# A hybrid decoder layer on eight cores: the norm vectors spread by fp32 products with ones, the identity cast on VectorE, the first weight piece ahead, and new instruction orders

### Which function is being tuned?

```python
def rms_norm(x, g):
    return x * rsqrt(mean(x * x, -1) + 1e-6) * g

h = rms_norm(x, norm_g)                    # x: (4096, 1024)
u, q, k, v, g_lr, q_xa, gate = split(h @ w_in)   # 1024, 256, 256, 512, 16, 512, 2048
u = causal_depthwise_conv(u, conv_w, conv_b)     # width 4
y_lru = rg_lru(u, w_a, b_a, w_i, b_i, lam)       # a_t = exp(-8 r softplus(-lam)); h_t = a_t h_{t-1} + bx_t
y_gla = gla(q, k, v, g_lr, w_g2, b_g, norm_gla)  # chunks of 64, 4 heads, state 64 x 128
mem_n = rms_norm(mem, mem_norm_g)                # mem: (256, 1024)
y_xa = cross_attention(q_xa, mem_n @ w_mem_kv)   # 4 heads of 128, 256 memory rows
y = concat(y_lru, y_gla, y_xa) * silu(gate)      # 2048 wide
out = rms_norm(x + y @ w_out, final_norm_g)
```

### What was edited?

- The three norm vectors are one DRAM row of 3072 floats. It goes to one partition (`RW`); six fp32 products of a row of ones with 512 of its columns put it on all partitions in PSUM, and VectorE copies the results to `NGB`, `FGB` and `MGB`. This stands first in TensorE's and VectorE's lists. The three loads of 512 KB go away.
- The identity is loaded in fp32 by SyncE's queue, first, and cast to bf16 by VectorE. The other constants are loaded later, by `cstl`, and their first users wait for them.
- `PV` and the row are loaded on ScalarE's queue.
- In GpSimd's list the first weight piece and `wgll` stand before `wail`; the other pieces have a new order too.
- The lists of all five engines have a new order in the prologue, the loop and the epilogue. The loop has the same steps in another order.

```diff
     wai_d = dram("wai", [128, 2 * 1024])
     pv_d = dram("pvec", [128, NPV])
     wg4_d = dram("wg4", [128, 256])
-    rows_d = dram("rows", [3, 128, D])
+    rows_d = dram("rows", [1, 3 * D])
     cst_d = dram("cst", [128, NCC])
...
+        with contextlib.ExitStack() as ses:
+            IDF = ses.enter_context(nc.sbuf_tensor("IDF", [128, 128], F32))
+            ONF = ses.enter_context(nc.sbuf_tensor("ONF", [1, 128], F32))
+            ses.enter_context(nc.sbuf_tensor("RWPAD", [128, 768], F32))
+            RW = ses.enter_context(nc.sbuf_tensor("RW", [1, 3 * D], F32))
...
-            e.wait_ge(ld_cst, 16)
+            e.wait_ge(ld_rows, 16)
+            e.wait_ge(p_onf, 1)
+            for gi in range(6):
+                b = begin(("gb", gi), RA if gi < 4 else RT)
+                e.matmul(out=PB[b][:, :], lhsT=ONF[:, :], rhs=RW[:, gi * 512:(gi + 1) * 512], start=True, stop=True).then_inc(full[b], 1)
+            e.wait_ge(d_idn, 1)
             e.wait_ge(p_init, 1)
             tr(0, 0)
             tr(0, 1)
             u(0, 0)
+            glr(0)
             u(0, 1)
+            lg(0, 0)
+            lo(0)
+            lg(0, 1)
             u(0, 2)
-            glr(0)
-            lg(0, 0)
-            lg(0, 1)
             u(0, 3)
-            tr(1, 0)
+            lg(0, 2)
+            k(0)
             u(0, 4)
             q(0)
-            lo(0)
+            tr(1, 0)
             u(0, 5)
-            lg(0, 2)
-            k(0)
+            u(0, 6)
             lg(0, 3)
             tr(1, 1)
             lg(0, 4)
-            u(0, 6)
-            glr(1)
-            u(0, 7)
+            g(0, 0)
             lg(0, 5)
+            v(0, 0)
             mtr(0)
             g(0, 1)
+            lg(0, 6)
+            u(0, 7)
...
             for t in range(T0, NT - 1):
                 if 0 <= t - 1 < NT:
-                    u(t - 1, 6)
                     lg(t - 1, 3)
                 if 0 <= t - 2 < NT:
-                    pvm(t - 2, 1)
                     outb(t - 2, 0, 1)
+                if 0 <= t - 1 < NT:
+                    lg(t - 1, 4)
+                if 0 <= t - 2 < NT:
                     outa(t - 2, 1, 0)
                 if 0 <= t - 1 < NT:
-                    sc(t - 1, 0, 1)
-                    lg(t - 1, 4)
-                    u(t - 1, 7)
-                    kv(t - 1)
...
+            e.dma_start(out=PV[:, :], in_=pv_d[:, :]).then_inc(ld_pv, 16)
+            e.dma_start(out=RW[:, :], in_=rows_d[:, :]).then_inc(ld_rows, 16)
             e.wait_ge(ld_pv, 16)
             e.activation(out=TMP[:, 0:8], in_=PV[:, PV_LAM:PV_LAM + 8], func=AF.Exp, scale=-1.0).then_inc(a_lam, 1)
...
+                if t == 0 and j == 0:
+                    e.wait_ge(*released("gb", 1))
                 e.wait_ge(p_rsa, t + 2 if t else j + 1)
                 if t == 1:
...
                 e.wait_ge(p_rso, m + 1)
                 if m == 0:
-                    e.wait_ge(ld_fg, 16)
+                    e.wait_ge(*released("gb", 3))
                 e.scalar_tensor_tensor(out=x[:, :], in0=x[:, :], scalar=RSO[:, m % 4:m % 4 + 1], in1=FGB[:, :], op0=ALU.mult, op1=ALU.mult).then_inc(d_fin, 1)
...
             def cscan(t):
+                if t == 0:
+                    e.wait_ge(ld_cst, 16)
                 e.wait_ge(*released("lo", t))
...
+                if t == 0 and j == 0:
+                    e.wait_ge(ld_cst, 16)
                 e.wait_ge(*filled("att", t, j))
                 if t:
...
             def mxn(mc):
                 e.wait_ge(p_mrs, mc + 1)
-                e.wait_ge(ld_mg, 16)
+                e.wait_ge(*released("gb", 5))
                 e.wait_ge(*filled("tr", 1, mc))
...
+            for gi in range(6):
+                b, _ = slot["gb", gi]
+                e.wait_ge(*filled("gb", gi))
+                e.tensor_copy(out=(NGB, FGB, MGB)[gi // 2][:, gi % 2 * 512:(gi % 2 + 1) * 512], in_=PB[b][:, :]).then_inc(free[b], 1)
+                if gi == 1:
+                    e.wait_ge(ld_idn, 16)
+                    e.tensor_copy(out=CST[:, C_ID:C_ID + 128], in_=IDF[:, :]).then_inc(d_idn, 1)
             e.wait_ge(ld_pv, 16)
             e.tensor_scalar(out=DP[:, 24:26], in0=PV[:, PV_BG:PV_BG + 2], scalar1=-1.0, scalar2=None, op0=ALU.mult)
             e.tensor_scalar(out=DP[:, 0:16], in0=PV[:, PV_BA:PV_BA + 16], scalar1=0.5, scalar2=None, op0=ALU.mult)
             e.wait_ge(a_lam2, 1)
             e.tensor_scalar(out=DP[:, 16:24], in0=TMP[:, 8:16], scalar1=-4.0, scalar2=None, op0=ALU.mult).then_inc(d_const, 1)
-            e.wait_ge(ld_ng, 16)
...
+            def cstl():
+                e.dma_start(out=CST[:, C_ONE:], in_=cst_d[:, C_ONE:]).then_inc(ld_cst, 16)
+
...
+            e.memset(ONF[:, :], 1.0).then_inc(p_onf, 1)
             e.memset(NEGH[:, :], -0.5)
...
             e.memset(SA[1][:, :, :], 0.0)
             e.memset(SBF[0][:, :, :], 0.0)
             e.memset(DEC[1][:, :, :], 1.0).then_inc(p_init, 1)
-            e.dma_start(out=CST[:, :], in_=cst_d[:, :]).then_inc(ld_cst, 16)
             e.wait_ge(p_init, 1)
             e.wait_ge(*x_loaded("A", 0, 0))
-            wail()
             w1l(0)
             wgll()
+            wail()
+            rs0(0)
             w1l(1)
-            rs0(0)
             rs0(1)
+            cast(0, 0)
             w1l(7)
+            cast(0, 1)
+            rsa(1)
+            cstl()
+            cast(0, 2)
+            halo(1)
             w1l(2)
             w1l(6)
-            cast(0, 0)
-            cast(0, 1)
+            rsm(0)
+            w1l(8)
+            cast(0, 3)
+            bx(0, 0)
+            dec(0)
+            cast(0, 4)
             wkvl(0)
-            halo(1)
             wkvl(1)
-            w1l(8)
-            rsa(1)
-            rsm(0)
-            cast(0, 2)
+            bx(0, 1)
+            cast(0, 5)
+            cast(0, 6)
+            rsm(1)
+            y(0, 0)
...
             def mxl(mc):
                 e.dma_start(out=MX[mc][:, :], in_=mem_d[mc * 128:(mc + 1) * 128, :]).then_inc(ld_mx[mc], 16)
 
-            def fgl():
-                e.dma_start(out=FGB[:, :], in_=rows_d[1]).then_inc(ld_fg, 16)
-
-            def mgl():
-                e.dma_start(out=MGB[:, :], in_=rows_d[2]).then_inc(ld_mg, 16)
-
             def w2gl(i):
                 if i == 0:
                     e.wait_ge(d_mhb, 2)
                     e.wait_ge(d_w2g, 1)
                 e.dma_start(out=W2G[:, :, :].rearrange("p c n -> p (c n)"), in_=w2_d[2][:, i * 2048:(i + 1) * 2048]).then_inc(ld_w2g, 16)
 
+            e.dma_start(out=IDF[:, :], in_=cst_d[:, C_ID:C_ID + 128]).then_inc(ld_idn, 16)
             lxa(0, 0)
             lxa(0, 1)
-            e.dma_start(out=PV[:, :], in_=pv_d[:, :]).then_inc(ld_pv, 16)
-            e.dma_start(out=NGB[:, :], in_=rows_d[0]).then_inc(ld_ng, 16)
             lxa(1, 0)
             e.dma_start(out=NX[:, 0, :], in_=wg4_d[:, :]).then_inc(ld_wg, 16)
             lxa(1, 1)
             mxl(0)
             mxl(1)
             lxa(2, 0)
-            fgl()
+            trk(0)
+            lxo(0, 0)
             lxa(2, 1)
-            mgl()
             w2gl(0)
-            trk(0)
             w2gl(1)
             tp(0, 0)
+            trx(2, 0)
+            lxo(0, 1)
+            tp(0, 1)
+            lxa(3, 0)
+            trk(1)
             for t in range(T0, NT - 1):
-                if 0 <= t - 2 < NT:
-                    lxo(t - 2, 0)
-                if 0 <= t + 1 < NT:
-                    lxa(t + 1, 0)
-                if 0 <= t - 2 < NT:
-                    tp(t - 2, 1)
-                if 0 <= t - 1 < NT:
-                    trk(t - 1)
-                if 0 <= t - 2 < NT:
-                    lxo(t - 2, 1)
-                if 0 <= t < NT:
-                    trx(t, 0)
+                if 0 <= t < NT:
...
```

More of the change, by code:

```diff
@@ L450, in pe_program @@
             lg(0, 4)
-            u(0, 6)
-            glr(1)
-            u(0, 7)
+            g(0, 0)
             lg(0, 5)
+            v(0, 0)
             mtr(0)
             g(0, 1)
+            lg(0, 6)
+            u(0, 7)
+            v(0, 1)
+            g(1, 0)
+            glr(1)
+            u(1, 0)
+            u(1, 1)
             mtr(1)
[L458 to L461, removed]
+            lg(0, 7)
             mk(0)
-            lg(0, 6)
+            mk(1)
+            xq(0, 0)
+            kv(0)
             lo(1)
             mv(0)
+            att(0, 0)
             mv(1)
[L467 to L472, removed]
-            xq(0, 1)
-            sc(0, 0, 0)
+            sc(0, 0, 0)
+            xq(0, 1)
+            g(1, 1)
+            sc(0, 0, 1)
+            sc(0, 1, 0)
+            att(0, 1)
+            v(1, 0)
+            o(0, 0)
+            g(0, 4)
+            lg(1, 0)
+            ones(0, 0)
+            g(0, 5)
             u(1, 2)
+            g(0, 2)
+            u(1, 3)
             g(0, 3)
-            sc(0, 0, 1)
-            att(0, 1)
+            g(0, 6)
+            g(0, 7)
             xq(1, 1)
```

(212 more changed lines are left out.)

689 lines of the change are left out of this document (313 added, 376 removed).

### Where does the old version spend its time?

One profiled execution on the slowest core, in us unless ns is written; L12 is line 12 of the kernel. 1 busy time (PEld: TensorE's weight loads), 2 busy tenths in 40 slices (PEclk: granted clock), 3 DMA queues, 4 the chain that ended last, 5 costly groups with the idle time before them and its releaser, 6 DMA issues.

```text
span 966.9 us, 26723 instructions; the slowest of 8 cores (964.0 to 966.9 us)
## 1 busy us (share of the span) xinstructions
PE 868.2 (90%) x7104; PEld 620.5 (64%) x7104; DVE 716.4 (74%) x1389; ACT 788.2 (82%) x1564; POOL 430.0 (44%) x832
## 2 busy tenths in 40 slices
PE   0527699999999999999999999999999999999986
PEld 0324575767677676767676676868676776767652
DVE  1526566787969697887969697887969697978773
ACT  2236388888989899889888899888889898989882
POOL 3301324454645362553546363544546453625461
PEclk9778799999999999999999999999999999999998
DMA  8999572242362605142334414042432424031213
GB/s 191 209 196 194 117 132 71 47 116 68 77 105 68 115 23 123 38 115 67 87 97 78 105 45 121 19 120 62 110 74 77 105 71 112 23 83 56 62 55 99
DMA packets 89918, 90.27 MB, mean 93 GB/s; under 512 B 74160, under 2 KB 74544, under 8 KB 87728
## 3 DMA queue, kind: packets, MB, share of 16 engines
q1 hardware_dynamic: 87328, 73.06, 30.4%
q0 software_dynamic: 2448, 15.50, 9.6%
HBM read 69.44 MB, written 16.78 MB: 89 GB/s over the span
## 4 chain that ended last, share of the span: by engine, by line
PE 55%; ACT 11%; issue 11%; DMA 9%; DVE 9%; POOL 3%; DVEq 0%; POOLq 0%; ACTq 0%; SPq 0%
PE pb L256 21%; PE pb L395 11%; PE pb L383 11%; PE pb L241 7%; DMA MGB<-rows 3%; DVE P L1319 2%; DMA MX<-mem 2%; ACT LM L752 2%; DMA KTM<-KD 2%; ACT JUNK L694 1%; DVE LM L1214 1%; PE pb L250 1%; ACT LU L723 1%; ACT L752 1%; POOL sgl L1670 1%
## 5 line engine op out<-in xcount | busy, mean ns | idle before, releaser
L256 PE MATMUL pb<-ht,W 128*128 128x256 bf16 x3072 | 364.6, 274 | 3.3 <-DVE IU L1206 2.0
L256 PEld LDWEIGHTS pb<-ht,W 128*128 128x128 bf16 x3072 | 298.6, 98 | 56.0 <-issue 9.1
L1192 DVE SCALAR_TENSOR_TENSOR LU<-pb,PV,LU 128x256 f32<-128x256 f32 x384 | 170.0, 476 | 33.5 <-ACT LU L723 18.0
L241 PE MATMUL pb<-ht,W 128*128 128x259 bf16 x1024 | 137.7, 282 | 40.7 <-DVE IU L1206 21.0
L1662 POOL TENSOR_TENSOR LM<-LM,IU 128x256 f32<-128x256 f32 x128 | 87.0, 681 | 155.6 <-ACT LM L757 153.8
L241 PEld LDWEIGHTS pb<-ht,W 128*128 128x128 bf16 x1024 | 99.5, 100 | 66.1 <-issue 48.5
L723 ACT ACTIVATE LU<-pb,PV 128x256 f32<-128x256 f32 x128 | 70.2, 560 | 66.8 <-PE pb L241 65.9
L1668 POOL COPY HST<-LM 128x1 f32<-128x1 f32 x128 | 56.1, 438 | 151.8 <-DVE LM L1214 151.8
L383 PE MATMUL pb<-W,sgl 128*128 128x512 bf16 x512 | 120.5, 379 | 1.6 <-POOL sgl L1670 1.6
L395 PE MATMUL pb<-W,sgx 128*128 128x512 bf16 x512 | 120.6, 379 | 0.0
L1214 DVE TENSOR_TENSOR_SCAN LM<-LA,HST,LM 128x256 f32<-128x256 f32 x128 | 104.3, 817 | 4.2 <-POOL LM L1662 2.2
(11 more groups left out here) (130 smaller groups left out, 1516.6 us busy)
## 6 DMA issues: line engine op xcount, KB each, us to landing
xl<-x SPq DMA_DIRECT2D x64, 512.0 KB, 4.2
out<-xl SPq DMA_DIRECT2D x31, 512.0 KB, 2.7
W<-w POOLq DMA_DIRECT2D x12, 1024.0 KB, 32.4
WKV<-wkv POOLq DMA_DIRECT2D x2, 1024.0 KB, 36.8
W2G<-w SPq DMA_DIRECT2D x2, 1024.0 KB, 13.0
MX<-mem SPq DMA_DIRECT2D x2, 512.0 KB, 22.1
NGB<-rows SPq DMA_DIRECT2D x1, 512.0 KB, 9.3
WAI<-wai POOLq DMA_DIRECT2D x1, 512.0 KB, 11.4
```

The lines of the kernel that those rows point to most:

```text
L241: m = e.matmul(out=PB[b][:, 0:T + 3], lhsT=W1[:, P_L + c // 4, dc, (c % 4) * 128:(c % 4 + 1) * 128], rhs=HT[t % 2][:, dc, HALO - 3:HALO + ...
L256: m = e.matmul(out=PB[b][:, off + i * T:off + (i + 1) * T], lhsT=W1[:, piece, dc, (c0 + i) * 128:(c0 + i + 1) * 128], rhs=HT[t % 2][:, dc, ...
L1192: m = e.scalar_tensor_tensor(out=LU[:, n % 4, :], in0=PB[b][:, kk:kk + T], scalar=pv(PV_CONVW + 4 * c + kk), in1=LU[:, n % 4, :], op0=ALU. ...
```

### How fast was the old version?

| | before |
| --- | --- |
| median of 3 runs | 967.88 us (967.39 to 968.11) |
| profiled execution, own time | 968.41 us |
| its span on core 3, the slowest | 966.9 us |
| TensorE busy in the span | 868.2 us (90%) |
| ScalarE, VectorE, GpSimd busy | 788.2 (82%), 716.4 (74%), 430.0 us (44%) |
| granted TensorE clock, mean of core 3 | 0.974 |

### Did it help?

Change in run time: -0.7%.

| | before | after |
| --- | --- | --- |
| median | 967.88 us | 961.48 us |
| ratio to before, 95% interval | | 0.993 (0.9916 to 0.9943) |
| slowest core of the profiled execution | 966.9 us | 959.9 us |
| TensorE busy on that core | 868.2 us | 875.7 us |
| its mean granted clock | 0.974 | 0.986 |

The change takes 6.4 us off, 0.7%. That is 0.5 us outside the range that was given, and less than half of the 17 us of the sum.

A forecast was written before the change was run, and what follows sets the result against it. The prediction took TensorE to bound the steady part, and the head to be held by the wait ending in MGB's load. It summed 21 + 4 - 2 - 6 = 17 us, loop at zero, to 951 us, range 939 to 961 us.

The forecast's parts named there:

- the sum: Whole kernel: 21 + 4 - 2 - 6 = 17 us expected gain, all from the head, with the loop at zero.
- The wait for MGB: Head, 57 to 78 us: TensorE's 21.0 us wait goes once the three 512 KB loads are taken out.
- less 6 us for weights: Head: part of the 21.0 us becomes waits for weight pieces, so 6 us is taken back.
- 6.2 us on its core: Head: TensorE's wait for the transpose of the keys, 6.2 us, was expected to stay.
- The bytes: Head, DMA engines full to about 97 us: 1.5 MB less, about 8 us; bound by bytes alone, 960 us.
- The first weight piece ahead (4 us): Head: the first projection waits 8.7 us for its weights; 4 us of that counted as gain.
- the products (2 us): Head: six fp32 products and their copies before the first normalization cost 2 us, mostly under the weights' load.
- The loop at zero: Loop: new order gives back at most TensorE's 13.6 us idle time, or costs as much; put at zero.
- The side: Whole kernel: faster than before, chance 0.92; within 0.2% 0.03; slower 0.05.
- the strongest rival: Loop: new order costs 1.5 us in each of 13 iterations, 20 us in all, time 971 us; slower 0.05.

### Why was the prediction wrong?

The main cause: the change took 9.9 us off the head, where 17 us were expected, because the wait of 21 us behind the load of MGB was not worth its length; and its new order made each period of the loop 0.53 us longer (53.71 to 54.24 us), 6.4 us over the twelve periods between the stores of tiles 0 and 12, where zero was expected. The tail gave 4.1 us. Point by point:

- **The wait for MGB was to be worth its own length, less 6 us for weights.** This step failed. It read 21.0 us of idle TensorE as 21 us that would come back. With MGB's load alone moved to the front, the wait went and the time stayed: 964.75 against 964.45 us on the median core of one die. On the core that was read, 16.7 us of this wait went, 7.6 us came back because the memory rows, now behind MGB, landed late for VectorE, and 9.1 us at the transpose of the keys. That transpose was issued 10 us earlier (74.1 instead of 84.0 us) and landed at the same time (101.0 and 101.5 us), so TensorE's wait for it grew from 7.9 to 17.0 us. The prediction saw that wait, 6.2 us on its core, and let it stand; it asked which weights would be missing, and not what else shares the queues.
- **The mechanism.** While weights were queued, the transpose and the weight pieces took turns on the DMA engines: 47 packets of SyncE's queue beside 47 of GpSimd's in 2 us, and so on from 80 to 96 us. When the weights ran low in the kernel before, it was 159 beside 39. The transpose has 544 small packets, 34 on each engine. Beside weights to its end it took 20.8 to 30.4 us, on all cores of five kernels, and 2.4 us alone in the loop. The Trainium skill, in "DMA: Bandwidth & Descriptors", section "Queues, rings and completion order", says that each DMA engine goes round between the queues that have work, one packet at a time. By that rule a transpose of many small packets pays about one large packet for each of its own, and the trace agrees, with the counts above. With MGB early and two weight pieces (2 MB) held back until the transpose was through, it landed at 88.9 us instead of 101.0 us, and the time fell by 3.2 us (0.9964). How much of that the held pieces give with MGB late was not run.
- **The bytes.** The 1.5 MB were put at 8 us. The new loads with the old orders, products included, took 2.6 us off (961.85 against 964.45 us), a third of it. The keys came 2.8 us earlier, and VectorE waited 9.7 us for the memory rows, early in its old list.
- **The first weight piece ahead (4 us) against the products (2 us).** In sum near: the first projection starts at 23.88 us instead of 26.7 us. In its parts the second was too small for what it names: each of the six products ran as two instructions of 1.06 us, and the first normalization started 5.1 us later (18.21 against 13.12 us). What saved the sum is that the weights had held the projection for 8.7 us, and the products went on under that, as the prediction had it.
- **The head's new order was not in the sum, and the head's gain hangs on it.** With the changed kernel's orders and loads the keys are issued 20 us earlier (64 against 84 to 86 us). Beside the weights they take 23.6 us instead of 15.6 to 19.2 us, and still land at 88.1 us; TensorE waits 1.0 us for them, and for the memory rows VectorE doesn't wait at all. The orders alone, with the old loads, brought two of four cores to the first tile's store at 188 us instead of 196 us. The two others stayed at 196 us, because the transpose of P took 25 us on them, and the time stayed too (964.9 us). So neither half gives the 9.9 us: orders and loads have to come together.
- **The head gave part of it back at 108 us.** The transpose of P was issued at 108.6 us, beside weight pieces issued at 92.5, 97.8, 101.1 and 104.2 us, took 17.6 us, and TensorE waited 6.9 us for ScalarE's step behind it. With the piece of 104.2 us and the one after it held back until the transpose had landed, the kernel became about 5 us faster still (median core 951.5 us, 13.0 us less than before, where the change alone has 7.7 us). It is the same collision as that of the keys, moved.
- **The loop at zero.** This step failed too, by as much as the whole kernel gained. The prediction bounded the loss by TensorE's idle time, 13.6 us, and called it as likely to fall as to rise. New orders with old loads had 54.19 to 54.31 us a period, old orders with new loads 53.67 to 53.75 us: it is the orders. Of TensorE's two waits in a period, that for GpSimd's cast grew from 0.80 to 1.05 us, and one of 0.55 us for VectorE's gate step is new. Behind the first stands this: GpSimd's gating product now starts beside two long steps of VectorE and takes 2.23 us, and the cast behind it takes 1.39 us instead of 0.40 us. With the cast moved ahead of the product the wait for it went and the period fell to 53.81 to 53.93 us, which is 0.4 of the 0.53 us; but the kernel before had waited for the cast too, so how the 0.53 us divide between cast and gate step is not shown. The Trainium skill, in "SBUF — State Buffer", section "SBUF: two separate sides", says that VectorE and GpSimd share a pair of ports as a lock held for a whole instruction, for steps of VectorE with two inputs in SBUF among others; the trace agrees, as the product ends 1.0 us after VectorE's first long step and the cast 0.3 us after the second, and in the kernel before none of the 32 such products took over 1.17 us.
- **The side and the rival.** Faster was right, and the strongest rival, a loop longer by 1.5 us a period, had the right mechanism at three times its size. What stays open is the last 0.1 us of the period, where one more exchange only moved the wait to another releaser, and the 4.1 us of the tail, which neither the orders alone (a tail of 121.5 to 123.3 us) nor the loads alone (123.5 to 124.9 us) gave in full (120.9 us).

### What carries over to other kernels?

Before a wait is counted as gain, ask what the next step behind it waits for, and whether that comes earlier too. A load moved to the front of a queue moves others back: here the memory rows came too late for VectorE. A transpose by DMA with many small packets is slow for as long as weight pieces are queued beside it. Issued 10 us earlier, it moved one packet for each of the weights' until they ran out, and landed no sooner; issued 20 us earlier, it landed 13 us sooner. If TensorE needs it before a weight piece, hold the piece back until the transpose has landed. When a change brings a new order of a loop, read the period between two equal events first, and TensorE's waits in it in both kernels; half a microsecond in each of twelve periods was as much as the whole net gain.

### What did the runs show of the hardware?

A transpose of the keys (128x512 bf16, 544 packets) lands 2.4 us after its issue in the loop. In the head it takes 13.0 to 30.4 us, on all cores and in all kernels in which it was read: 13.0 to 19.2 us where the weights run low before its end, 20.8 to 30.4 us where they don't. While both have work, SyncE's queue and GpSimd's have equal numbers of packets (47 and 47 in 2 us). A row of ones times 512 fp32 columns runs as two matmul instructions of 1.06 us at the granted clock of 1.00 (2.4 GHz). A GpSimd product of 128x512 bf16 takes 1.16 us alone and 2.23 us where it starts beside a VectorE step with two inputs in SBUF.
